# A decoder layer on eight cores: products of token slots and decayed keys in float32 in place of split parts

**Trace summary.** How to read it: one execution, slowest core, us unless ns; L and a number is a source line. 1 busy time by engine, 2 the same in 40 slices (tenths; PEclk the granted TensorE clock), 3 DMA queues, 4 the chain that set the end, 5 groups by cost and what they waited for, 6 DMA issues and landing times.

```text
span 378.6 us, 6216 instructions; the slowest of 8 cores (374.5 to 378.6 us)
## 1 busy us (share of the span) xinstructions
PE 363.8 (96%) x2402; PEld 314.7 (83%) x2402; DVE 243.3 (64%) x423; ACT 211.0 (56%) x343; POOL 90.3 (24%) x73
## 2 busy tenths in 40 slices
PE   5999999998999998999999999999999999999993
PEld 4766867776778997899899798899899888889982
DVE  3992497899994998423163111334569888887584
ACT  4991948699899638503014020425358676766554
POOL 2069000003010000980007676692330000000000
PEclk9799999999999998999999999999999999999998
DMA  8991750416045616820199999907998999999401
GB/s 183 338 323 46 225 166 28 140 55 221 3 139 183 178 57 208 261 91 2 55 258 336 336 339 345 325 9 251 270 318 330 312 331 327 334 346 322 141 0 55
DMA packets 22476, 77.50 MB, mean 205 GB/s; under 512 B 2672, under 2 KB 3504, under 8 KB 22320
## 3 DMA queue, kind: packets, MB, share of 16 engines
q1 hardware_dynamic: 21296, 73.70, 60.5%
q10 hardware_dynamic: 1152, 3.41, 2.9%
HBM read 76.58 MB, written 0.52 MB: 204 GB/s over the span
## 4 chain that ended last, share of the span: by engine, by line
PE 65%; DVE 16%; ACT 6%; DMA 5%; POOL 4%; issue 3%; SPq 0%; DVEq 0%; ACTq 0%; POOLq 0%
PE ps L591 19%; PE ps L1057 8%; PE ps L677 7%; PE ps L807 6%; PE ps L1094 6%; PE ps L601 4%; PE ps L956 4%; DMA raw_h<-wstream 3%; POOL w_lo L519 3%; DVE w_lo L1421 2%; DVE lru_xc L1521 2%; DMA raw_own<-wstream 2%; DVE lru_ix L1544 1%; PE ps L638 1%; POOL w_hi L514 1%
## 5 line engine op out<-in xcount | busy, mean ns | idle before, releaser
L514 POOL TENSOR_SCALAR w_hi<-raw_own 128x1024 fp32r<-128x1024 f32 x12 | 16.0, 1342 | 110.1 <-DVE lru_ix L1544 53.4
L1421 DVE TENSOR_TENSOR w_lo<-raw_own,w_hi 128x1024 fp32r<-128x1024 f32 x27 | 32.5, 1218 | 1.8 <-ACT w_hi L1136 1.8
L1136 ACT ACTIVATE w_hi<-raw_own 128x1024 fp32r<-128x1024 f32 x23 | 23.9, 1053 | 4.9 <-DMA raw_own<-wstream 2.8
L591 PEld LDWEIGHTS ps<-ht,raw_early 128*128 128x128 f32 x208 | 24.6, 190 | 0.6
L591 PE MATMUL ps<-ht,raw_early 128*128 128x130 f32 x208 | 24.9, 274 | 0.0
L601 PE MATMUL ps<-a_hi,w_hi 128*128 128x512 f32 x64 | 21.0, 409 | 0.0
L591 PEld LDWEIGHTS ps<-h_own,raw_own 128*128 128x128 f32 x160 | 18.5, 190 | 2.8 <-issue 2.8
L601 PE MATMUL ps<-a_lo,w_hi 128*128 128x512 f32 x64 | 19.9, 391 | 0.0
L601 PE MATMUL ps<-a_hi,w_lo 128*128 128x512 f32 x64 | 19.7, 390 | 0.0
L1057 PE MATMUL ps<-w_hi,ht_hi 128*128 128x512 f32 (+1 forms) x48 | 19.5, 407 | 0.0
L591 PE MATMUL ps<-h_own,raw_own 128*128 128x130 f32 x160 | 19.3, 277 | 0.0
(11 more groups left out here) (294 smaller groups left out, 1022.2 us busy)
## 6 DMA issues: line engine op xcount, KB each, us to landing
raw_own<-wstream SPq DMA_DIRECT2D x52, 512.0 KB, 7.4
raw_early<-wstream SPq DMA_DIRECT2D x28, 512.0 KB, 7.4
raw_h<-wstream SPq DMA_DIRECT2D x26, 512.0 KB, 8.3
raw_gla<-wstream SPq DMA_DIRECT2D x14, 512.0 KB, 8.9
x<-xT SPq DMA_DIRECT2D x7, 512.0 KB, 10.5
raw_own<-xtok SPq DMA_DIRECT2D x7, 512.0 KB, 5.9
raw_h<-wstream ACTq DMA_DIRECT2D x4, 512.0 KB, 6.0
mem_raw<-memT SPq DMA_DIRECT2D x1, 1024.0 KB, 4.8
```

The source lines that it names most:

```text
L514: pool.tensor_scalar(w_hi[:, i % SPLIT, :], raw(n)[:, :], 1.0, 1.0, ALU.mult, ALU.mult).then_inc(s_hi["pool"], 1)
L591: mm = pe.matmul(out, w[:, k * P:(k + 1) * P], rhs(k), start=(i == 0), stop=(i == KT - 1))
L1136: act.activation(w_hi[:, i % SPLIT, :], raw(n)[:, :], ACT.Identity).then_inc(s_hi["act"], 1)
L1421: dve.tensor_tensor(w_lo[:, i % SPLIT, :], raw(n)[:, :], w_hi[:, i % SPLIT, :].bitcast(F32), ALU.subtract).then_inc(s_lo["dve"], 1)
```

**Starting point.**

| what | before |
|---|---|
| median of the runs | 379.88 us |
| the profiled execution: its own time / span of the slowest core | 380.69 / 378.6 us |
| PE, PEld busy | 363.8 (96%), 314.7 (83%) us |
| DVE, ACT, POOL busy | 243.3 (64%), 211.0 (56%), 90.3 (24%) us |
| HBM read | 76.58 MB, 204 GB/s over the span |
| share of the chain that ended last: PE / DVE / ACT / DMA / POOL | 65 / 16 / 6 / 5 / 4% |
| idle time of PE ahead of the products of L807, released by DVE kd_lo (L1653) | 1.8 us |
| share of L807 in the chain | 6% |

**Computes.**

```python
h = _rmsnorm(x, g_mix[l])
u = h @ w_in[l]                       # q, k, v, output gate, decay code, xr, xg
# per chunk, per head:
k_dec = k * jnp.exp(b_last[:, :, None, :] - b)
state = jnp.exp(b_last)[..., None] * state + jnp.einsum('bhjd,bhje->bhde', k_dec, v)
```

**Patch.** Token slots `xt` are no longer split: TensorE reads the raw slot and the decayed keys in float32, with one matmul for each product. ScalarE writes the decayed keys once as float32 (`kd_tok`); `kd_lo` on VectorE goes. The roundings and differences of the seven token slots go on ScalarE, VectorE and GpSimd. A raw token slot is free when its products are done. Block 0 waits for keys 4 and 5 as its banks come up, at products 4 and 6.

```diff
-SPLIT_KINDS = ("xr", "k", "xk", "xt", "xv", "up", "out")
+SPLIT_KINDS = ("xr", "k", "xk", "xv", "up", "out")
...
-HI_BY_ACT = {("xr", 0), ("xr", 1), ("xr", 3), ("k", 0), ("k", 1), ("xk", 4), ("xk", 5)} | {("xt", c) for c in range(5)}
+HI_BY_ACT = {("xr", 0), ("xr", 1), ("xr", 3), ("k", 0), ("k", 1), ("xk", 4), ("xk", 5)}
...
-        kd_hi = at("kd_hi", [P, PRE, 2 * P], F32R, R2 + 16 * KIB)
-        kd_lo = at("kd_lo", [P, PRE, 2 * P], F32R, R2 + 23 * KIB)
+        kd_tok = at("kd_tok", [P, PRE, 2 * P], F32, R2 + 16 * KIB)
...
-                pe.wait_ge(s_klo, c // 2 + 1)
+                pe.wait_ge(s_ktok, c + 1)
                 for k in range(KT):
-                    if c == 0 and k % 6 == 0:
+                    if c == 0 and k in (0, 4, 6):
 
-                        pe.wait_ge(s_xke, 6 if k else 5)
+                        pe.wait_ge(s_xke, 4 if k == 0 else k // 2 + 3)
                     out = ps[:, (k // 2 + 2) % 4, k % 2 * 2 * P:(k % 2 + 1) * 2 * P]
-                    for m, (w, kt) in enumerate(((w_hi, kd_hi), (w_hi, kd_lo), (w_lo, kd_hi))):
-
-                        mm = pe.matmul(out, w[:, SPLIT_AT[n] % SPLIT, k * P:(k + 1) * P], kt[:, c, :],
-                                       start=(c == 0 and k % 2 == 0 and m == 0),
-                                       stop=(c == PRE - 1 and k % 2 == 1 and m == 2))
+                    mm = pe.matmul(out, raw(n)[:, k * P:(k + 1) * P], kd_tok[:, c, :], start=(c == 0 and k % 2 == 0),
+                                   stop=(c == PRE - 1 and k % 2 == 1))
...
-            round_weights("xt", 0)
...
-            round_weights("xt", 1)
...
-                act.activation(kd_hi[:, c, :], ps[:, 4 + c // 2, c % 2 * 2 * P:(c % 2 + 1) * 2 * P], ACT.Identity,
-                               scale=srec[:, c:c + 1]).then_inc(s_khi, 1)
-
-            for c in range(2, 5):
-                round_weights("xt", c)
+                act.activation(kd_tok[:, c, :], ps[:, 4 + c // 2, c % 2 * 2 * P:(c % 2 + 1) * 2 * P], ACT.Identity,
+                               scale=srec[:, c:c + 1]).then_inc(s_ktok, 1)
...
-            rest_weights("xt", 0)
...
-            rest_weights("xt", 1)
...
-            for c in range(PRE):
-                both = min(PRE, c // 2 * 2 + 2)
-                dve.wait_ge(s_khi, both)
-                ins = dve.scalar_tensor_tensor(kd_lo[:, c, :], ps[:, 4 + c // 2, c % 2 * 2 * P:(c % 2 + 1) * 2 * P],
-                                               srec[:, c:c + 1], kd_hi[:, c, :].bitcast(F32), ALU.mult, ALU.subtract)
-                if c + 1 == both:
-                    ins.then_inc(s_klo, 1)
             key(5)
-            rest_weights("xt", 2)
-            rest_weights("xt", 3)
...
-            rest_weights("xt", 4)
```

More of the change, by code:

```diff
@@ L389, in build @@
         s_kq = sem("own_k_q_beside")
-        s_kd, s_kt, s_khi, s_klo = sem("k_decayed"), sem("k_turned"), sem("k_token_hi"), sem("k_token_ready")
+        s_kd, s_kt, s_ktok = sem("k_decayed"), sem("k_turned"), sem("k_token_ready")
         s_qe, s_r1, s_r1e = sem("q_decayed"), sem("last_key_value"), sem("last_key_value_kept")
@@ L833, in _ @@
             key_x_products(0)
-            pe.wait_ge(s_klo, 3)
+            pe.wait_ge(s_ktok, 6)
             for h in range(GLA_HEADS):
@@ L856, in _ @@
             pe.wait_ge(s_qk, 1)
-            pe.wait_ge(s_klo, 4)
+            pe.wait_ge(s_ktok, PRE)
             for j in range(2):
```

**Forecast.** TensorE, busy from 147.4 to 178.0 us, was taken to set the time around the change. Float32's 2.8 us less 3.4 us for pause and clock gave -0.6 us: 379.88 to 379.3 us, 8 in 10 between 377.3 and 381.3.

**Effect.** Change in run time: +0.66%.

The kernel became slower by 0.66%: the ratio of the times is 1.0066, with a 95% interval of 1.0048 to 1.0084. The median rose from 379.89 to 382.06 us; the ratio times 379.89 is 2.5 us.

The account below looks back on a forecast made before the run.

Parts of the forecast that it names:

- the price of float32: Products of the seven token blocks on TensorE: 3.46 us a block for 3.06, 0.40 us more each, 2.8 us over seven.
- the pause that goes: TensorE's idle time ahead of the first block, waiting for kd_lo: 1.8 us, expected to vanish.
- the clock that fell behind it: First block behind the idle time took 4.61 us in place of 3.06 at a lowered clock: 1.55 us expected back.
- The relay to the end: From TensorE's stretch to the loads at 187 us: the summed -0.6 us is passed on whole.
- The late loads: Slower-side rival: raw slots free later, loads some 10 us later hold up last keys and first mixer products; no own chance.
- the clock might fall: Slower-side rival in the float32 stretch: two blocks at the lower clock cost 7 us, about 387.5 us; no own chance.
- Work taken from the other engines: Five roundings on ScalarE, five differences on VectorE, two pairs on GpSimd go; nothing on the path waits for them.

**Why the prediction missed.**

I forecast 379.3 us, 0.6 us less; the kernel took 382.06 us, 0.66% more. **The main cause of the slowdown is that one float32 matmul of 128x256 takes more of TensorE's time than the three matmuls of split parts that it replaces, by 4.1 us over the 56 products, in a stretch where all of TensorE's time reaches the end.** With the float32 products alone, and all of the split work still done and waited for, the kernel was 3.8 us slower (ratio 1.0099, 1.0065 to 1.0133).

Two terms of my sum failed. I set the price of float32 at 2.8 us where it was 4.1, and I set the pause that goes, with the clock that fell behind it, at 3.4 us where they were worth 1.5. The second is the larger miss, 1.9 us for 1.3. With the price alone put right my sum would have come to +0.7 us, with the pause and clock alone to +1.3; with both it comes to +2.6.

In the later runs I compare cores whose granted clock was 0.97 or more, by their mean span, and call them undisturbed.

**The price of float32: too low.** I said 3.46 us a block for 3.06, 0.40 more, 2.8 in all. The direction was right, the size was not. The 3.46 us came from a run of eight float32 products that followed other matmuls without a break, the 3.06 from a block behind small products, and a block behind small products takes 0.13 to 0.19 us more for the same matmuls. Like set against like, in two kernels without a pause, gives 3.46 for 2.92 and 3.65 for 3.05 us a block, 25.27 for 21.20 us in all: 4.07 us. The profile before had the better figure: split matmuls start every 0.12 us, so three take 0.36 us, and eight products 2.88, not 3.06.

**The pause and the clock, the larger miss: they were there, but I took one core for all.** I counted 1.8 us of idle time ahead of block 0 and 1.55 us more because the clock fell behind it. The idle time is gone in the changed kernel on every core. But before the change the way from the turned keys to block 0 had been some 2.0 us longer than after it only on the four cores that came there first, and 0.2 to 0.7 us longer on the three that came last (1.1 on the eighth), 1.3 us on the mean. TensorE began to turn the keys at 139.6 to 142.8 us, by core, but block 0 only at 146.0 to 147.9, on every core 0.9 to 1.0 us behind the start of VectorE's second parts (`kd_lo`). The clock fell on one core of eight, the one that the page shows: its products spanned 28.8 us, those of the others 27.3 to 27.4. The stretches of two cores of the kernel before, from 147.5 to 152 us, first core 2, then core 0 (columns: from:to, length, busy us and count of PE, PEld, DVE, ACT, POOL; granted clock, DMA share, GB/s):

```profile
147.50:152.00 4.50, 4.50 (x26) 4.50 (x27) 4.50 (x9) 2.39 (x3) 0.00 (x0) 0.62 0.72 248
```

```profile
147.50:152.00 4.50, 4.50 (x38) 3.79 (x37) 4.50 (x9) 2.62 (x5) 2.63 (x1) 1.00 0.76 284
```

Core 0 had as long a pause (2.0 us) and kept 1.00; so did three cores of the kernel with float32 products alone, with pauses of 1.8 to 1.9 us and products of 31.3 us. The 1.55 us are thus worth 0.2 us on the mean of eight. Pause and clock together give 1.5 us, where I had counted 3.4; with the split parts kept and the pause taken away, by splitting the token slot of block 1 behind the decayed keys in place of ahead of them, undisturbed cores came out at 374.45 for 376.20 us, 1.75 us less.

**Sum with the measured terms:** 4.1 - 1.5 = 2.6 us. It is a sum for the mean of the cores, and there undisturbed cores measured 2.3 us more (378.54 for 376.27). The slowest core's 2.5 us lies as near, but that is not explained core by core: those that came last had only 0.2 to 0.7 us of pause to lose, and which core is the slowest changes from one execution to the next. The two parts add up in either order, within the noise of a few tenths: float32 costs 4.1 us with the pause in place and 4.7 us without, the pause 1.75 us with split parts and 1.3 to 1.85 us with float32 (undisturbed cores).

**The relay to the end held.** I said that the difference is passed on whole through the loads behind the mixer's first operands. When the changed kernel multiplied only half of the columns in six of the seven blocks, the products were 9.9 us shorter and undisturbed cores 9.5 to 10.1 us faster. TensorE was busy for all of the 30.6 us from 147.4 to 178.0 us both before and after, and from the start of the last product to the end of the span it took 201.1 to 202.9 us before and 201.2 to 202.7 us after, on all eight cores.

**The late loads held nothing up.** I named as the strongest way to the slower side that raw slots free later might delay keys 6 and the mixer, or that the clock might fall. The kernel was slower, but by neither: the granted clock was 1.00 through the float32 stretch, and TensorE went from the products to the state and on to keys 6 without waiting. (The 387.5 us that I named for a fallen clock is no sum of my own figures: 379.3 and 7 make 386.3.)

**Work taken from the other engines bought nothing by itself.** On the slowest cores of the two profiles VectorE's busy time was 7.5 us less, ScalarE's 4.1 and GpSimd's 9.2, and only what stood ahead of block 0 was on the path.

The Trainium skill, page "FP8 and Floating Point Precision", section "TensorE Precision Notes", says that true FP32 makes four passes through the array, one for each pair of high and low parts. This trace comes near that ratio: the records of float32 products start 0.216 us apart (3.46 us over 16), which is 0.43 us for the two of one product with 256 columns, against 0.12 us for a rounded matmul, 3.6 times as much and not 4. The three products of split parts leave out the one of the two low parts and take 0.36 us. No run here shows the passes themselves.

**What to carry to other kernels.**

Where TensorE is the path, three matmuls of split parts beat one in float32 at 256 columns (0.36 for 0.43 us; no other width was set side by side) as long as the splitting is done off the path; before giving them up, look whether a pause can be had by moving the split that holds up the first product. Set the durations of two forms against each other only where they start in the same way, by the distance between starts, not by pieces of a chain with different neighbours. And read a pause on all cores before counting it: one that other engines end is long only on cores that come early, and three of the four slowest cores of the profile before were those that came last.

**What the runs showed of the hardware.**

- A pause of about 2 us ahead of the same work took the clock to its lower level on one core and not on another: 0.62 and 1.00 over the next 4.5 us. On the core where it fell, rounded matmuls of 256 columns then started every 0.213 us in place of 0.12. In a kernel where block 2 had to wait, TensorE was busy for 1.54 of 5 us on one core and the next 5 us ran at 0.50, which is 1.2 of 2.4 GHz; on another core, busy for 1.55 of 5 us, the next 5 us came out at 0.68.
- VectorE and GpSimd were slow where they ran side by side. Seven products of VectorE (`lev`, two inputs in SBUF) took 2.50 us on one core and 8.53 us on a core where GpSimd's splits had begun first; on the first core, where VectorE had the lead, GpSimd's rounding took 6.38 us, and 1.04 later on. GpSimd's timeline on that core:

```profile
147.71 6.38 POOL L514 TENSOR_SCALAR w_hi<-raw_own 128x1024 fp32r<-128x1024 f32 x1 [41.27 <-DMA raw_own<-xtok]
...
160.02 1.04 POOL L514 TENSOR_SCALAR w_hi<-raw_own 128x1024 fp32r<-128x1024 f32 x1
```

The Trainium skill, page "GPSIMD Engine Reference", section "Specifications", says that GpSimd shares its SBUF interfaces with VectorE and contends with its instructions that have two inputs in SBUF; these rows agree, though no run here takes the work of one of the two away. With VectorE's work put off by one difference of 1.2 us, three cores had products that spanned 32.3 to 33.2 us where others had 27.2, the fallen clock included; with the order put back all had 27.2 to 27.3.
- A matmul of rounded parts with 256 columns starts every 0.12 us; the records of float32 products start every 0.216 us with 256 columns and about every 0.11 us with 128 (1.98 us for 16, of which some 0.15 are the entry).
